# Summing the adaptive-modulation partials by transposes and a VectorE sum, with longer zero products and rebalanced early copies

**Profiler page.** How to read it: one execution, slowest core, us unless ns; L and a number is a source line. 1 busy time by engine, 2 the same in 40 slices (tenths; PEclk the granted TensorE clock), 3 DMA queues, 4 the chain that set the end, 5 groups by cost and what they waited for, 6 DMA issues and landing times.

```text
span 434.0 us, 6742 instructions
## 1 busy us (share of the span) xinstructions
PE 419.0 (97%) x2616; PEld 368.9 (85%) x2616; DVE 269.1 (62%) x535; ACT 128.3 (30%) x314; POOL 129.8 (30%) x103
## 2 busy tenths in 40 slices
PE   7799999999999999999999999999999999999993
PEld 3477888989999999898999998999978888888883
DVE  6655683411127667737666465685594988888875
ACT  3747632111210002434245162362481000000000
POOL 1268642202223210284241322521004333333300
PEclk9899999999999999999999999999999999999998
DMA  8999600608211311202100120102582122222231
GB/s 286 424 416 409 258 2 0 243 0 284 99 50 42 108 48 50 54 8 51 22 35 8 48 56 8 49 2 56 107 286 98 56 98 91 86 82 83 89 146 48
DMA packets 22824, 47.59 MB, mean 110 GB/s; under 512 B 11205, under 2 KB 13637, under 8 KB 21481
## 3 DMA queue, kind: packets, MB, share of 16 engines
q1 hardware_dynamic: 22792, 47.16, 31.4%
HBM read 41.71 MB, written 6.36 MB: 111 GB/s over the span
## 4 chain that ended last, share of the span: by engine, by line
PE 88%; DVE 4%; DMA 2%; ACT 2%; issue 1%; SPq 1%; POOL 1%; DVEq 0%; POOLq 0%; ACTq 0%
PE proj_ps L721 15%; PE proj_ps L723 15%; PE proj_ps L722 15%; PE proj_ps L855 8%; PE proj_ps L856 8%; PE proj_ps L857 8%; PE s_ps L585 3%; PE s_ps L761 3%; DMA wada<-w_ada 2%; PE s_ps L784 2%; PE proj_ps L711 2%; PE proj_ps L679 1%; PE proj_ps L666 1%; DVE wo_lo L1349 1%; PE proj_ps L667 1%
## 5 line engine op out<-in xcount | busy, mean ns | idle before, releaser
L721 PE MATMUL proj_ps<-h_hi,w_hi 128*128 128x384 f32 x384 | 133.7, 348 | 0.0
L723 PE MATMUL proj_ps<-h_hi,w_lo 128*128 128x384 f32 x384 | 129.3, 337 | 0.0
L722 PE MATMUL proj_ps<-h_lo,w_hi 128*128 128x384 f32 x384 | 129.3, 337 | 0.0
L1468 POOL TENSOR_TENSOR w_lo<-w_raw,w_hi 128x1024 fp32r<-128x1024 f32 x16 | 41.1, 2570 | 139.6 <-ACT w_hi L994 139.5
L721 PEld LDWEIGHTS proj_ps<-h_hi,w_hi 128*128 128x128 f32 x384 | 72.4, 189 | 2.9 <-issue 1.1
L722 PEld LDWEIGHTS proj_ps<-h_lo,w_hi 128*128 128x128 f32 x384 | 72.5, 189 | 0.8
L723 PEld LDWEIGHTS proj_ps<-h_hi,w_lo 128*128 128x128 f32 x384 | 72.4, 188 | 0.0
L855 PE MATMUL proj_ps<-wo_hi,m_hi 128*128 128x512 f32 (+1 forms) x152 | 58.8, 387 | 0.8 <-DVE mixed L1242 0.8
L856 PE MATMUL proj_ps<-wo_lo,m_hi 128*128 128x512 f32 (+1 forms) x152 | 58.5, 385 | 0.0
L857 PE MATMUL proj_ps<-wo_hi,m_lo 128*128 128x512 f32 (+1 forms) x152 | 58.4, 384 | 0.0
L1237 DVE SCALAR_TENSOR_TENSOR mixed<-th,proj_ps 128x384 f32<-128x384 f32 x24 | 13.3, 553 | 53.7 <-ACT th L1008 53.7
(11 more groups left out here) (193 smaller groups left out, 603.2 us busy)
## 6 DMA issues: line engine op xcount, KB each, us to landing
w_raw<-w_in SPq DMA_DIRECT2D x18, 512.0 KB, 5.4
wada<-w_ada SPq DMA_DIRECT2D x8, 1024.0 KB, 19.1
xs<-x_all SPq DMA_DIRECT2D x9, 512.0 KB, 8.4
xf<-x_all SPq DMA_DIRECT2D x9, 512.0 KB, 4.0
wada_late<-w_ada SPq DMA_DIRECT2D x2, 2048.0 KB, 8.0
y_out<-yr SPq DMA_DIRECT2D x8, 512.0 KB, 2.9
wo_raw<-w_out SPq DMA_DIRECT2D x4, 512.0 KB, 3.4
wo_rest<-w_out SPq DMA_DIRECT2D x4, 512.0 KB, 8.7
```

Of the source, the lines that this page charges most:

```text
L721: pe.matmul(bank[:, 0:CW], w_hi[:, w, k, :], hi, start=(k == 0), stop=False)
L722: pe.matmul(bank[:, 0:CW], w_hi[:, w, k, :], lo, start=False, stop=False)
L723: mm = pe.matmul(bank[:, 0:CW], w_lo[:, w, k, :], hi, start=False, stop=(k == KT - 1))
L1468: pool.tensor_tensor(w_lo[:, b % 2], w_raw[:, b % RAW], w_hi[:, b % 2].bitcast(F32), ALU.subtract).then_inc(wlo_done, 1)
```

**Old kernel.**

| what | value |
|---|---|
| median of 3 runs | 434.88 us (434.4 to 435.58) |
| profiled execution, span | 434.0 us |
| TensorE busy | 419.0 us (97%) |
| VectorE busy | 269.1 us (62%) |
| ScalarE busy | 128.3 us (30%) |
| GpSimd busy | 129.8 us (30%) |
| mean granted TensorE clock | 0.993 |

**Reference program.**

```python
def _front(x, c, pos, w_ada, b_ada, w_in):
    mod = jax.nn.silu(c) @ w_ada + b_ada              # c: 9 rows of 1024, w_ada: 1024 x 3072
    shift, scale, gate = jnp.split(mod, 3, axis=-1)
    h = _layer_norm(x) * (1.0 + scale[:, None, :]) + shift[:, None, :]
    proj = h @ w_in                                   # 1024 x 2304
    ...
```

**Change tried.**

`select` becomes four transposes of 128x128, and `modulation` gets a reduction on VectorE that adds the four groups out of PSUM before the bias is added; the 128x9 matrix leaves the constants. `keep_busy` runs eleven products of zeros instead of eight. ScalarE makes two of the six early copies instead of three and normalises tile 3 before the first of them; VectorE makes four.

```diff
-CONST_ENDS = list(itertools.accumulate((9 * KT, P, 9, 24, 4, 4, 2)))
+COPIED_BY_ACT = 2
+CONST_ENDS = list(itertools.accumulate((9 * KT, P, 24, 4, 4, 2)))
...
+    ada_rows = place("ada_rows", [P, 4, 9])
...
     def copied(eng, e):
-        eng.wait_ge(xc_a if e < 3 else xc_v, e % 3 + 1)
+        if e < COPIED_BY_ACT:
+            eng.wait_ge(xc_a, e + 1)
+        else:
+            eng.wait_ge(xc_v, e - COPIED_BY_ACT + 1)
...
                 for m in range(4):
-                    mm = pe.matmul(o_ps[:, 9 * m:9 * m + 9], part[:, a % 2, P * m:P * (m + 1)], sel[:], start=True, stop=True)
+                    mm = pe.transpose(o_ps[:, P * m:P * (m + 1)], part[:, a % 2, P * m:P * (m + 1)], ident[:])
                 mm.then_inc(sel_done, 1)
...
-            keep_busy(8)
+            keep_busy(11)
             x_transpose(0, 1)
...
             normalise(2)
+            normalise(3)
             early_copy(0)
-            normalise(3)
             early_copy(1)
             normalise(4)
-            early_copy(2)
             normalise(5)
...
-                sums = o_ps[:, 0:36].rearrange("p (k s) -> p k s", s=9)
+                groups = o_ps[:].rearrange("p (k g s) -> p k s g", g=4, s=32)[:, :, 0:9, :]
+                link(dve.tensor_reduce(ada_rows[:], groups, AX.X, ALU.add))
...
-                    last = dve.scalar_tensor_tensor(dst[:, ks, :], sums[:, 2 * m:2 * m + 2, :], one, bias, ALU.add, ALU.add)
+                    last = dve.scalar_tensor_tensor(dst[:, ks, :], ada_rows[:, 2 * m:2 * m + 2, :], one, bias, ALU.add, ALU.add)
...
-            early_copy(3, 4, 5)
+            early_copy(2, 3, 4, 5)
```

More of the change, by code:

```diff
@@ L309, in hybrid_step @@
     PT3 = place("PT3", [P, 256])
-    consts = place("consts", [P, 9 * KT + P + 9 + 24 + 4 + 4 + 2])
+    consts = place("consts", [P, 9 * KT + P + 24 + 4 + 4 + 2])
     cT = consts[:, 0:9 * KT].rearrange("p (k s) -> p k s", s=9)
-    ident, sel, bT, psc, skp, sks = (consts[:, a:b] for a, b in CONST_PARTS)
+    ident, bT, psc, skp, sks = (consts[:, a:b] for a, b in CONST_PARTS)
     thc = place("thc", [P, KT, 9])
     cpad = place("cpad", [P, KT, 32])
+    ada_rows = place("ada_rows", [P, 4, 9])
     shT = place("shT", [P, KT, 9])
@@ L1579, in tables @@
     ident = np.eye(P, dtype=np.float32)
[L1580 to L1584, removed]
+    return cos, np.ascontiguousarray(sin), ident
 def kernel(x_prompt, x_sample, cache_k, cache_v, state_pool, c_prompt, c_sample, w_ada, b_ada, w_in, attn_sinks, w_pool,
@@ L1592 @@
     A = np.asarray
-    cos, sin, ident, sel = tables()
+    cos, sin, ident = tables()
     perm = head_dims()
@@ L1601 @@
         "x_all": np.concatenate([A(x_prompt)[0], A(x_sample).reshape(-1, D)], 0).reshape(TILES, P, D),
-        "consts_d": np.concatenate([c_all.T.reshape(KT, P, 9).transpose(1, 0, 2).reshape(P, 9 * KT), ident, sel, A(b_ada)[0].reshape(24, P).T,
+        "consts_d": np.concatenate([c_all.T.reshape(KT, P, 9).transpose(1, 0, 2).reshape(P, 9 * KT), ident, A(b_ada)[0].reshape(24, P).T,
                                     A(pool_scale)[0].reshape(4, P).T, np.repeat(sinks.reshape(4, 2).T, QB, axis=0),
```

**Outcome.** Change in run time: +0.48%.

The changed kernel takes 437.76 us (median of 6 executions, 435.98 to 438.24) against 435.25 us for the kernel before beside it: ratio 1.0048, 95% interval 1.0034 to 1.0062. It is slower by about 2.5 us, outside the predicted range. The profiled execution spans 436.5 us, before 434.0.

The account below looks back on a forecast made before the run. Up to about 20 us loads and TensorE at its lower clock were taken to bound the kernel, then TensorE, busy to the end. Gains of 0.9 + 0.4 = 1.3 us gave 433.5 us, range 432.5 to 434.8.

Parts of the forecast that it names:

- The clock stays up through the first adaptive product: TensorE's early idle stretch: three more zero products fill most of it, so the granted clock, 0.50 from 15.3 to 17.0, stays up.
- The raised clock is worth 0.9 us: Adaptive product: its first half saves 0.94 us at the upper clock; about 0.9 us of gain lies on the path.
- The added zero products do not delay the transposes: Start of the kernel: three more zero products fill TensorE's idle time while the transposes wait for normalised tiles anyway.
- The load of the adaptive product's second half bounds the gain: Adaptive product's second half: its 1 MB of weights arrives not before 17.8 us, against a start at 18.74.
- A select falls to 0.60 us and the sum costs 0.3: Each slice: select from 1.06 to about 0.60 us; added VectorE sum of 144 values 0.3 us, plus its completion.
- In slices 0 and 1 the shorter select and the added sum cancel: Slices 0 and 1, where modulation is waited for: shorter select and added VectorE sum cancel, no net gain.
- Slice 2's select gives 0.4, slice 3's nothing: Slice 2's select, in a full TensorE stretch, gives 0.4 us; slice 3's is absorbed by a later wait for ScalarE.
- The sum of 1.3 us: Whole kernel: 0.9 us from the adaptive product plus 0.4 from slice 2's select, carried through by TensorE, busy to the end.
- The slower ending that was named: Selects and first products: clock falls later; with modulation longer four times, 436.4 us; chance of ending slower 0.06.

**Why the prediction was wrong.**

The kernel became 2.5 us slower (437.76 against 435.25 us) where 1.3 us of gain was forecast. The main cause: the new VectorE sum put its result into SBUF, so that each bias addition behind it reads two inputs from SBUF, and begun while GpSimd's subtraction ran, such an addition lasted until that subtraction had ended. In slice 0 it met GpSimd's 2.35 us subtraction for the first weights, begun 0.11 us earlier, and took 2.28 us instead of 0.18. With the sum written to PSUM and all else as changed, the addition took 0.18 us beside that subtraction and the kernel 434.50 us; with the sum in SBUF and the subtraction begun after the modulation, 434.57. The kernel before, with nothing but a copy of its sums to SBUF added, rose to 439.11. The Trainium skill, page "SBUF — State Buffer", section "Who interferes with whom", says: "A DVE instruction with two SBUF inputs contends with a GpSimd instruction that reads SBUF". These traces agree, for a scalar-tensor-tensor operation of 18 elements for each partition (0.18 us against 2.28).

The trace of the kernel before already held a smaller wait of this kind. A VectorE product with both inputs in SBUF took 1.00 us where a GpSimd run lasted until 60.45, and one like it, at 62.44 with GpSimd idle, 0.56:

```profile
59.01 1.44 POOL L1481 TENSOR_TENSOR h_lo<-hx,h_hi 128x256 fp32r<-128x256 f32 x2 [0.46 <-DVE hx L1190]
59.86 1.00 DVE L1218 TENSOR_TENSOR rt<-rt,sinT 128x384 f32<-128x384 f32 x1
```

A second loss hangs on the first. TensorE stood idle for 2.43 us behind the stalled addition, and 0.6 us after it had begun again the granted clock fell to its lower level, from about 25.5 to 28.9 us (0.82 on average from 23.7 to 33.4). With nine more zero products in that wait, the stall unchanged, the clock was 1.00 and the kernel took 436.37 us. The loss of 3.3 us against the kernel with the sum in PSUM is thus 1.9 us of stall and 1.4 of clock. The clock part seems not to come in every execution: four of the changed kernel's six took 437.76 to 438.24 us at a mean clock of 0.991 or 0.992, two 435.98 and 436.47 at 0.994, without a trace that shows why. The Trainium skill's page "TensorE: Matmul & The Clock Gate", section "HAM oscillation — how this bites in real kernels", describes such a loss, a wait of TensorE followed by work at the lower clock; here the wait was for VectorE and not for a load.

Point by point:

- The clock stays up through the first adaptive product: this came out (1.00 instead of 0.50 from 15.3 to 17.0 us, first half 1.07 instead of 1.94 us), but it is not shown that the three added zero products did it. With eight and the copy to SBUF the profile had 1.00 there too.
- The raised clock is worth 0.9 us: mis-sized. The lower clock there was in the one profile read, but only five of 38 further executions of the kernel before had its low mean clock. Eleven zero products alone gave 435.56 us against 435.13, no gain (interval 0.9999 to 1.0019).
- The added zero products do not delay the transposes: wrong in one profile, that of the kernel before with eleven zero products, where they held the transposes back by about 0.4 us; ScalarE's copies and normalisations, one behind the other, then set the time at which the partials leave PSUM. In the changed kernel TensorE still waited 0.33 us for a normalised tile.
- The load of the adaptive product's second half bounds the gain: right; TensorE waited for it, 0.62 us, until 18.23.
- A select falls to 0.60 us and the sum costs 0.3: right, 0.60 to 0.66 and 0.30 to 0.31.
- In slices 0 and 1 the shorter select and the added sum cancel: this is the step that failed. It counted the length of the added operation and left the bias addition behind it at its old length, without asking where its inputs now lie and what runs on GpSimd at that time. In slice 0 the addition took 2.28 us instead of 0.18. In slice 1, where GpSimd was idle, nothing stalled, and the stretch to slice 2's product became 0.49 us shorter: there the gain was put too low, since TensorE, busy for 9.69 of the 9.70 us from 23.7 to 33.4 in the kernel before, did not wait for that modulation.
- Slice 2's select gives 0.4, slice 3's nothing: right, 0.45 for slice 2; and from slice 3's adaptive product to the last of TensorE's waits before 62 us it is 18.22 against 18.17 us.
- The sum of 1.3 us: with the stall taken away the three parts together gave 0.7 (434.50 against 435.19). In its profile the two stretches with the selects of slices 1 and 2 were 0.48 and 0.45 us shorter than before, 0.9 in all, so nothing is left for the clock.
- The slower ending that was named, a clock that falls later over the first products, did occur, but as a follower of the stall; the stall was not in the prediction.

**What to carry to other kernels.**

When an intermediate moves from PSUM to SBUF, look at the operation that reads it next: if its other input is in SBUF too, it can wait for a whole GpSimd operation, however few elements it has (2.28 us for 18 here). The profile shows a stalled operation as a busy one, so compare the duration of one instruction with that of its like (0.18, 0.31, 0.66 and 2.28 us for the same 18 elements) and look for a GpSimd row that ends with it. Leaving the result in unused PSUM columns kept all four additions at 0.18 us; starting the GpSimd operation behind the modulation removed the stall of slice 0, the one that cost time.

**What the runs showed of the hardware that was not expected.**

An addition of 18 elements for each partition with both inputs in SBUF lasted 2.28 us beside a GpSimd subtraction of 2.35; with one input in PSUM it lasted 0.18 beside the same subtraction. The price depends on the start, as far as the recorded starts tell: begun within 0.01 us of a subtraction it cost 0.18, 0.11 us behind the start of another nearly all of that one's length. The 128x144 sum out of PSUM, with its result in SBUF, took 0.31 us in slice 2 inside a GpSimd run (38.98 to 39.29, the run from 35.69 to 39.61), the same as where GpSimd was idle.
